# Squares of two norms in layer 0 added on VectorE before the TensorE sum

**Profiler page.** The page is one execution under the profiler, slowest core; times in us unless marked ns, Lnnn a source line. Parts: engine busy times, 40 slices in busy tenths (PEclk is TensorE's granted clock), DMA queues, the critical chain, the costliest instruction groups (busy, mean ns, idle before and its releaser), DMA issues.

```text
span 1315.6 us, 20547 instructions; the slowest of 8 cores (1297.4 to 1315.6 us)
## 1 busy us (share of the span) xinstructions
PE 1165.2 (89%) x8750; PEld 897.3 (68%) x8750; DVE 574.8 (44%) x871; ACT 523.6 (40%) x782; POOL 437.7 (33%) x281
## 2 busy tenths in 40 slices
PE   3999788799989799999999999778879767988998
PEld 1777575346657588888888877567768346867876
DVE  1446999745541200000000000365789641437876
ACT  3674337464332322222222122357333513126775
POOL 2543336103123545555454444446324101310000
PEclk9899899999999899989989999889876878998888
DMA  4122121000303132322323323212221001117984
GB/s 150 49 65 65 49 67 46 1 2 2 98 1 96 48 96 81 96 88 89 96 84 88 93 83 87 63 49 67 80 64 49 0 1 66 50 68 252 328 288 168
DMA packets 31851, 109.05 MB, mean 83 GB/s; under 512 B 3728, under 2 KB 3856, under 8 KB 31760
## 3 DMA queue, kind: packets, MB, share of 16 engines
q1 hardware_dynamic: 31760, 107.74, 26.2%
HBM read 107.20 MB, written 0.52 MB: 82 GB/s over the span
## 4 chain that ended last, share of the span: by engine, by line
PE 72%; DVE 16%; ACT 5%; issue 4%; POOL 3%; DMA 1%; SPq 0%; DVEq 0%; ACTq 0%; POOLq 0%
PE banks L1845 14%; PE banks L1846 14%; PE banks L1847 14%; PE banks L1932 5%; PE banks L1816 3%; PE banks L1817 3%; PE banks L1818 3%; PE banks L1803 2%; PE banks L2087 2%; PE banks L2071 2%; DVE TT L1398 2%; DVE INV_A L1363 2%; PE banks L2250 2%; PE banks L1809 1%; DVE banks L1382 1%
## 5 line engine op out<-in xcount | busy, mean ns | idle before, releaser
L1095 POOL TENSOR_TENSOR Wlo<-Wraw,Whi 128x1024 fp32r<-128x1024 f32 (+2 forms) x120 | 277.5, 2314 | 416.1 <-ACT Whi L637 416.1
L1845 PE MATMUL banks<-H_hi,Whi 128*128 128x512 f32 x656 | 278.1, 424 | 41.9 <-POOL H_lo L1081 15.2
L637 ACT ACTIVATE Whi<-Wraw 128x1024 fp32r<-128x1024 f32 (+2 forms) x120 | 123.4, 1029 | 406.4 <-PE banks L1847 406.3
L1846 PE MATMUL banks<-H_lo,Whi 128*128 128x512 f32 x656 | 270.4, 412 | 0.0
L1847 PE MATMUL banks<-H_hi,Wlo 128*128 128x512 f32 x656 | 270.0, 412 | 0.0
L1845 PEld LDWEIGHTS banks<-H_hi,Whi 128*128 128x128 f32 x656 | 133.0, 203 | 81.0 <-issue 37.1
L1846 PEld LDWEIGHTS banks<-H_lo,Whi 128*128 128x128 f32 x656 | 133.1, 203 | 29.0 <-issue 2.4
L1847 PEld LDWEIGHTS banks<-H_hi,Wlo 128*128 128x128 f32 x656 | 132.8, 202 | 28.7
L1727 DVE TENSOR_TENSOR tmp<-SG,banks 128x512 f32<-128x512 f32 x22 | 15.1, 687 | 238.5 <-PE banks L1847 238.5
L1710 DVE TENSOR_TENSOR X<-X,banks 128x512 f32<-128x512 f32 x16 | 11.0, 688 | 164.3 <-PE banks L1847 164.3
L1845 PE MATMUL banks<-A_hi,Whi 128*128 128x512 f32 x176 | 72.3, 411 | 0.0
(11 more groups left out here) (265 smaller groups left out, 2106.3 us busy)
## 6 DMA issues: line engine op xcount, KB each, us to landing
Wraw<-w_gu SPq DMA_DIRECT2D x44, 512.0 KB, 3.5
RAW<-w_gu SPq DMA_DIRECT2D x44, 512.0 KB, 5.9
Wraw<-w_in SPq DMA_DIRECT2D x40, 512.0 KB, 3.5
RAW<-w_down SPq DMA_DIRECT2D x22, 512.0 KB, 5.5
Wraw<-w_down SPq DMA_DIRECT2D x16, 448.0 KB, 3.4
Wraw<-w_out SPq DMA_DIRECT2D x8, 512.0 KB, 3.5
Wraw<-w_down SPq DMA_DIRECT2D x8, 512.0 KB, 3.6
RAW<-w_out SPq DMA_DIRECT2D x8, 512.0 KB, 5.6
```

The lines of the kernel that those rows point to most:

```text
L637: e.activation(Whi[:, slot, 0:width], Wraw[:, slot, 0:width], ACT.Copy).then_inc(w_hi, 1)
L1095: e.tensor_tensor(Wlo[:, slot, 0:width], Wraw[:, slot, 0:width], Whi[:, slot, 0:width].bitcast(F32), ALU.subtract).then_inc(w_lo, 1)
L1845: e.matmul(out_, w[0], a[0], start=first, stop=False)
L1846: e.matmul(out_, w[0], a[1], start=False, stop=False)
```

**Old kernel.**

| | before |
|---|---|
| time, median of 3 runs | 1315.33 us (1312.78 to 1318.33) |
| profiled execution | 1317.39 us |
| its span, slowest core (all cores) | 1315.6 us (1297.4 to 1315.6) |
| TensorE busy | 1165.2 us, 89% |
| VectorE busy | 574.8 us, 44% |
| ScalarE busy | 523.6 us, 40% |
| GpSimd busy | 437.7 us, 33% |
| chain that ended last | PE 72%, DVE 16%, ACT 5% |

**Reference program.**

```python
def rms_norm(x, g):
    xf = x.astype(jnp.float32)
    y = xf * lax.rsqrt(jnp.mean(xf * xf, axis=-1, keepdims=True) + NORM_EPS)
    return (y * g.astype(jnp.float32)).astype(x.dtype)

for l in range(DEPTH):                      # DEPTH = 2
    h = rms_norm(x, norm_attn[l]) @ w_in[l]
    ...
    x = x + jnp.concatenate([y_mla, y_gdn], axis=-1) @ w_out[l]
    hn = rms_norm(x, norm_ffn[l])
    x = x + (jax.nn.silu(hn @ w_gate[l]) * (hn @ w_up[l])) @ w_down[l]
```

**Modification.** VectorE adds up the squares of tiles 0 to 6 in `rstd`, and `sq_used` is now counted by VectorE for these; TensorE multiplies this sum by ones, and then the square of tile 7, both after the last projection of the stage. The order of ScalarE's program is as before.

```diff
                 e.wait_ge(x_loaded, 16)
+                def add_square(q, k):
+
+                    e.wait_ge(sq_ready, q + k + 1)
+                    if k == 1:
+                        e.tensor_tensor(rstd[:, :], sq[:, 0, :], sq[:, 1, :], ALU.add).then_inc(sq_used, 2)
+                    elif k:
+                        e.wait_ge(sq_used, q + k + 2)
+                        e.tensor_tensor(rstd[:, :], rstd[:, :], sq[:, k % 2, :], ALU.add).then_inc(sq_used, 1)
+
+                q0 = it * SQUARES
                 for half in range(KD // 2):
                     i = half * 2
                     for j in range(2):
                         residual(i + (T_OUT + j), j, i + j)
+                    for k in range(i - 2, i) if half else ():
+                        add_square(q0 + Q_FFN, k)
+                add_square(q0 + Q_FFN, KD - 2)
...
                 for j in range(KD):
                     residual(T_DOWN + j, j % 2, j)
+                    if j >= 3:
+                        add_square(q0 + SQUARES, j - 3)
+                for k in range(KD - 3, KD - 1):
+                    add_square(q0 + SQUARES, k)
...
-                def ffn_sums(i, first=False, last=False):
-                    for j in range(2):
-                        sum_squares(c("ones"), n0 + N_FFN, q0, i * 2 + (Q_FFN + j), j, first and j == 0, last and j == 1)
-
-                ffn_sums(0, first=True)
+                def all_squares(n_idx, q_idx):
+
+                    e.wait_ge(sq_used, q_idx + KD + 1)
+                    e.wait_ge(ln_ready, n_idx + 1)
+                    e.matmul(ss_bank[:, :], c("ones"), rstd[:, :], start=True, stop=False)
+                    sum_squares(c("ones"), n_idx, q_idx, KD - 1, 1, False, True)
+
                 for i in range(2, W_OUT // 2):
                     dense_pair(i, B_OUT, T_OUT)
-                    ffn_sums(i - 1)
-                ffn_sums(W_OUT // 2 - 1, last=True)
+                all_squares(n0 + N_FFN, q0 + Q_FFN)
...
-                def attn_sums(i):
-                    for k in range(2 * i, 2 * i + 2):
-                        sum_squares(c("ones"), n0 + SUMS, q0 + SQUARES, k, k % 2, k == 0, k == KD - 1)
-
-                down_pair(0)
-                for i in range(1, KD // 2):
+                for i in range(KD // 2):
                     down_pair(i)
-                    attn_sums(i - 1)
-                attn_sums(KD // 2 - 1)
+                all_squares(n0 + SUMS, q0 + SQUARES)
```

**After the run.** The kernel now needs 0.97% more time.

| | before | after |
|---|---|---|
| time, median of 4 runs | 1315.21 us (1312.78 to 1318.33) | 1328.51 us (1327.48 to 1407.13) |
| ratio to before (95% interval) | | 1.0097 (1.007 to 1.0125) |
| profiled execution | 1317.39 us | 1329.04 us |
| its span, slowest core (all cores) | 1315.6 us (1297.4 to 1315.6) | 1327.2 us (1295.2 to 1327.2) |
| VectorE busy | 574.8 us | 586.8 us |

The change makes the kernel about 1% slower.

A forecast was written before the change was run, and what follows sets the result against it. TensorE was taken as the bound in both stretches. Terms -6.9 + 3.2 + 0.7 + 0.5 gave -2.5 us, or 1312.8 us; the prediction was 1312.5 us, range 1307.5 to 1317.5.

The forecast's parts named there:

- VectorE and ScalarE idle there, so adds and later squares in the middle cost nothing.: Between projection pairs in both stretches: VectorE and ScalarE were taken to be idle, so moved work there would cost 0 us.
- Eight sums of 0.86 us taken out between tiles: 6.9 us gained.: Between projection pairs: four sums fewer on TensorE in each of two stretches, 0.86 us each, 6.9 us gained.
- Tail after the output projection: 3.2 us lost, by GpSimd's hold on the second add.: After the last output tile: GpSimd delays VectorE's add 5, so the root starts near 438.4, not 435.24, 3.2 us lost.
- the share of 0.5 allowed for the clock: At the sums: gaps ahead of them may find the clock at its lower level, 0.5 us allowed.
- Tail after the down projection: 0.7 us lost.: After the down projection: GpSimd idle, adds end near 836.5, root starts near 838.6, not 837.96, about 0.7 us lost.
- Sum.: Over both stretches and tails: -6.9 + 3.2 + 0.7 + 0.5 = -2.5 us, or 1312.8 us.
- The other side, named as GpSimd blocking both tails and the clock, near 1320.: Both tails: GpSimd blocks adds, TensorE's clock drops, 4 us more each, near 1320; slower by over 0.5% had chance 0.08.

**Why the prediction was wrong.**

**Main cause.** The kernel became 0.97% slower (0.7% to 1.25%) mainly because the change puts a wait between ScalarE and VectorE into the middle of the down projection, and TensorE stands still before tile 5. ScalarE squares tile 2 into a slot that is now free only when VectorE has added the squares of tiles 0 and 1, and VectorE does this behind the residual of tile 4. ScalarE's next instructions are the high halves of tile 5's weights. TensorE idles 5.6 us and then runs some 4 us at its lower clock: 23.1 us for a tile of 15.3, which is 7.8 of the 8.5 us that the change costs between the first residual and the norm behind the down projection. With that add one tile earlier, and all else of the change kept, the tile took 15.4 us and the kernel 1.0015 (0.9972 to 1.0059) of before. With the wait alone put into the kernel before, the tile took 22.6 us and the kernel 1.0057 (1.0006 to 1.0107) of before. What the slowest core lost beyond the 8.5 us is only in part explained, below.

**"VectorE and ScalarE idle there, so adds and later squares in the middle cost nothing."** This is the step that failed. The engines idle 10 to 15 us at a time, but ScalarE idles because it waits for a weight slot that will come free in the middle of the tile; it has work to do then that TensorE needs for the next tile. A square held until the end of the tile holds that work back, since each engine runs in the order of its program. The busy share said nothing of it; following `sq_used` from square 2 to the add, and asking which residual stands ahead of that add, would have shown it. In the output projection the same wait holds ScalarE less (2.2 us at most) and delays no weight: nothing is lost between its tiles.

**Eight sums of 0.86 us taken out between tiles: 6.9 us gained.** Right: the output projection's tiles became 3.5 us shorter, and two tiles of the down projection 1.6 us each, 6.7 us together (without tile 5's gap).

**Tail after the output projection: 3.2 us lost, by GpSimd's hold on the second add.** The mechanism was right, the size was not. The second of three adds ended only behind GpSimd's operation, and all adds ended 4.9 us behind the residual's start, where 4.8 were estimated. But the two sums then ran at the lower clock, after 5 us of an idle TensorE: 3.8 us from the first to the root, not 2.1. The tail lost 5.05 us, against 3.2 and the share of 0.5 allowed for the clock. The Trainium skill ("SBUF — State Buffer", section "Who interferes with whom") says that a VectorE instruction with two inputs in SBUF contends with a GpSimd instruction that reads SBUF. The trace agrees: an add that takes 0.69 us alone took 2.75 us beside GpSimd's subtraction, and the residual, with one input in PSUM, took 0.69 us throughout, beside GpSimd's work too.

**Tail after the down projection: 0.7 us lost.** 1.9 us on core 4 of the changed kernel, and 0.8 us on a core of the kernel with the first add one tile earlier; the difference is again the sums at the lower clock (3.1 us to the root, against 2.0).

**Sum.** Between the stages' ends: -6.7 between tiles, +5.05 and +1.9 in the tails, +7.8 at tile 5 and 0.4 in small differences make +8.5 us, where -2.5 was forecast. Without the loss at tile 5 the change is worth nothing: its tails give back what the sums gained (425.5 us from the first residual to the norm with the add one tile earlier, 425.8 before).

**The other side, named as GpSimd blocking both tails and the clock, near 1320.** That rival had the right sign: the tails lost 7 us together, 3.1 more than forecast, where it had 8 more. But these 7 us only cancel the gain between the tiles, and the gap was in neither tail.

**From 8.5 to 13 us.** This part stays open. The mean granted clock was 0.895 where it was 0.912 before, and two stretches at 0.81 stand out. One is not of the change: a stretch from 160 to 310 us, before any changed instruction, was on all cores of the kernel before with one wait more too, and absent on two cores of a kernel with only the output projection's half of the change. The other, a stretch from 790 us, right behind the gap, was on 8 of the 16 cores in two traces of the changed kernel, and cost 14 to 17 us on those (1326.3 against 1311.6 us for cores of one execution). It was on none of 16 with the first add one tile earlier, but also on none of 16 with the gap made by the wait alone. Whether the gap brings it is open. The Trainium skill ("TensorE: Matmul & The Clock Gate", section "Seeing it yourself") tells of a current limiter that takes a whole die to 13/16 of the clock while at least three of its cores run dense matmuls, for as long as the load lasts. The traces agree on the level, 0.81. They differ on the rest, and the measurement decides here: cores 0 and 1 had it at 790 us where cores 2 and 3, of the same die, had 1.00, and from 470 to 700 us all eight cores ran dense matmuls at 1.00.

**What to carry to other kernels.**

When the release of a buffer moves to another engine, follow the semaphore both ways in program order: what stands ahead of the new release, and what stands behind the wait. An engine that is idle most of the time can still feed the bottleneck from its queue at one fixed moment. And a reduction kept off the bottleneck engine must have its last steps short: what is gained between tiles is lost again if three adds and two sums follow the last tile, where everything waits.

**What the runs showed of the hardware.**

- The granted clock of 0.81 came in stretches of about 150 us by pairs of cores (0 and 1 had one without 2 and 3, 4 and 5 without 6 and 7) rather than by die, and at different places in executions of programs with the same instructions up to there. For a kernel on eight cores the slowest pair sets the time, so one stretch more, 14 to 17 us, is larger than the change's own cost of 8.5. Here the comparison of stages on cores with equal clock settled what totals could not.
- After 5.0 us without work on TensorE the two sums of the tail took 3.8 us to the root, after 3.0 us 2.0 to 3.4 us, by core and run; with TensorE busy before them, a float32 sum over 512 tokens costs 0.86 us.
- VectorE's add beside GpSimd's 2.35 us subtraction ended only 0.5 to 0.6 us after it, while GpSimd's own time did not grow (2.35 us, against 2.36 us before without an add beside it).
